# A hybrid SSM and attention block on eight cores: products of ones ahead of the first weights, and four pieces of work in another order

## The chip, the cores and the metric

The kernel runs on all 8 cores of one Trainium2 chip, one launch, each core with a program of its own data and the same instructions. The metric is the device time of the slowest core in microseconds (us). The cores share no data: each computes 128 of the 1024 tokens of the output, and what it needs of earlier tokens it computes again.

## The reference

One layer on x (1, 1024, 1024) in float32. All of it is in float32, and each core keeps to that by splitting operands into a high and a low part (fp32r) for the large products.

```
h = RMSNorm(x);  P = h @ W_in  -> z, xBC, dt, q, k, v
SSM heads : causal conv (4 taps) + SiLU on x/B/C, chunked scan with decays from dt,
            + d_skip * x, times SiLU(z), RMSNorm
attention : window of 128 (two chunks of 64), q/k RMSNorm, partial rotary, a sink per head
x = x + concat(ssm, attn) @ W_out
g, v = split(RMSNorm(x) @ W_ffn_in);  g = causal conv (3 taps) of g
x = x + (SiLU(g) * v) @ W_ffn_out          (D_FF = 2816)
```

## The kernel before, in words

All engines run programs of their own, written out by hand in order; they meet only at semaphores. SyncE (block.sync) issues every DMA. Weights come as units of 128 x 1024 float32 (512 KB), in the order of the list UNITS, into slots of raw; `unit(u)` waits until its slot's last user is done. Units 0 to 13 are the windows (k, v, C, q), then come the blocks (B, x), the late windows (z), W_out for attention and SSM, and the FFN's in FFN_ORDER. x itself comes in four chunks of 256 tokens: the one that holds the core's own tokens first (x_first), then `x_chunk(1)` to `x_chunk(3)` (1 MB each). Before the change `x_chunk(3)` stands between unit 7 and unit 8 (EARLY_SLOTS is 8).

**Start.** TensorE does `windows(p)`, p = 0 to 6, two units each, into PSUM banks pair_bank(p) that return after four pairs: `windows(6)` waits for `taken` 3, that is `take(2)` on VectorE (for p >= 4 in general `taken >= p - 3`). Between them stand `sum_x(i)` (sum of squares of chunk i) and `dt_chunk(i)`. For each chunk ScalarE squares it (`square_x`, L413) and makes the high part of h (`h_high`, L424 and L426); VectorE halves the squares (`halve_x`, L733 to L735) and makes the low part (`h_low`, L742, L744). VectorE's order at the end of this stage is invert_rms(1), halve_x(3), h_low(3), h_low(0), take(2), split_lo(0), take(3), ... The engine program of VectorE sets ones_r, a 128 x 128 tile of ones, as its third instruction (semaphore ones_set).

**Blocks.** For b = 0 to 9 `block_half(b, 0)` and `block_half(b, 1)` (L1328) multiply all 1024 tokens of h by one unit, in three passes (high x high, high x low, low x high). What belongs to the scan and to attention stands between and behind the halves. In each b TensorE does, as far as they are due: first half, `state(b - 4)` (L1353), `scores`, `turn_probs` for b = 5, 7, 9 (L1256; it waits for prob_done), second half, `scan_out(b - 4)` (L1377 to L1379), `turn_block(b - 1)` (L1339; waits for silu), `repeat_decays(b - 3)` (L1364), `values` for b = 5, 7, 9 (L1271; waits for probT_done). ScalarE in each b: copy_state, `silu_x(b - 1)` (L472), `copy_probT` for b = 5, 7, 9 (L456; waits for prob_turned), `exps` for b = 4, 6, 8 (L450), `conv_begin(b)` (L467), split_hi(b + 2), decay_exps(b - 3) (L478, L481). VectorE in each b: `take_half` twice (L891), tops, y_add, read_x(b - 3) (L916; waits for turned_x of turn_block(b - 1)), segments(b - 3) (L927), probs (L835), heads, mix_weights, then `convolve(b)` (L896, three taps); only for b = 9 does convolve stand ahead of read_x. After b = 9 TensorE goes on with `late_windows` and state(6), which waits for read_x(6).

**FFN.** For f = 0 to 21 (NF = 22) TensorE does `gate(f)` (L1150), `value(f + 4)` (L1435) while there is one, and `down(f - 4)` (L1461) (DOWN_LAG = 4); `turn_value(g)` (L1448) once for each group of four, after `copy_value(g)` on ScalarE (L517). Each unit of value and down is split ahead of its use: `split_hi` on ScalarE (L405) makes w_hi, then `split_lo` on VectorE (L719) makes w_lo. There are three buffers: a split waits until the product three splits back is done. TAIL is 17: up to f = 16 each f splits one unit of value and one of down; from f = 17 on AHEAD[f] names the down unit split before SiLU, and at f = 17 and f = 20 one more is split behind `hidden_high(f)`; f = 21 splits 20 and 21. In each f VectorE does `read_gate(f)` (L970), `hidden_low(f - 1)` (L995), `convolve_gate(f)` (L976), a split_lo, `hidden(f)` (L987) and, if due, one more split_lo. ScalarE does `conv_gate(f)` (L496), a split_hi, copy_value if due, `silu_gate(f)` (L501), a split_hi if due, `hidden_high(f)` (L507). FFN_ORDER sets the order of the units in DMA, of the splits, and must be TensorE's own.

Of the kernel before, what the change touches and what calls it, by code (L numbers as in the profile page):

```python
# [42 lines left out]
NF = D_FF // P  # L43
# [28 lines left out]
VALUES = [(g, i) for g in range(NG) for i in range(WIDTH[g] // P)]  # L72
DOWN_LAG = 4
TAIL = NF - 1 - GROUP
AHEAD = dict(zip(range(TAIL, NF), (NF - 8, NF - 6, NF - 5, NF - 4, NF - 2)))
FFN_ORDER = [("gate", 0)] + [("value", i) for i in range(GROUP + 1)]
for _f in range(1, NF + DOWN_LAG):
    if _f < NF:
        FFN_ORDER.append(("gate", _f))
    if _f + GROUP < NF:  # L80
        FFN_ORDER.append(("value", _f + GROUP))
    if _f >= DOWN_LAG:
        FFN_ORDER.append(("down", _f - DOWN_LAG))

WINDOWS = [("k", 0), ("k", 1), ("v", 0), ("v", 1), ("C", 0), ("C", 1)] + [("q", n) for n in range(8)]
# [88 lines left out]
def build():  # L174
# [179 lines left out]
    with ctx, nc.Block() as block:  # L354

        @block.sync
        def _(sp):
            def unit(u):
                if u == U_OUT:
                    sp.wait_ge(split_used, NB)  # L360
                    sp.dma_start(xe[:, :, :], xe_d).then_inc(xe_in, 16)
                if BEFORE[u] in SPLIT and slot(u) >= EARLY_SLOTS and u < U_OUT + SLOTS:
                    sp.wait_ge(split_used, NB)
                elif BEFORE[u] in SPLIT:
                    sp.wait_ge(w_lo_done, SPLIT.index(BEFORE[u]) + 1)
                elif BEFORE[u] is not None:
                    wait_used(sp, BEFORE[u])
                sp.dma_start(raw[slot(u)][:, :], w_d[u]).then_inc(raw_in[slot(u)], 16)  # L368

            def x_chunk(i):  # L370
                sp.dma_start(x_sb[:, chunk(i)], x_d[chunk(i)]).then_inc(x_in[i + 1], 16)  # L371

            sp.dma_start(vec[:, 0:NK], vec_d[:, 0:NK]).then_inc(gain_in, 16)
            for h in range(2):
                sp.dma_start(x_first[:, k_half[h]], x_d[chunk(0), :, k_half[h]]).then_inc(x_in[h], 16)
                unit(h)
            sp.dma_start(vec[:, NK:], vec_d[:, NK:]).then_inc(vec_in, 16)
            unit(2)
            sp.dma_start(posi[:, :], pos_d).then_inc(pos_in, 16)
            unit(3)  # L380
            x_chunk(1)
            unit(4)
            unit(5)
            x_chunk(2)
            sp.dma_start(wdt[:, :, :], wdt_d).then_inc(wdt_in, 16)
            sp.dma_start(cst[:, :], cst_d).then_inc(cst_in, 16)
            unit(6)
            unit(7)
            x_chunk(3)
            for u in range(EARLY_SLOTS, NU):  # L390
                unit(u)
            for n in range(2):
                cols = slice(n * 512, (n + 1) * 512)
                sp.wait_ge((o_left, o_right)[n], 1)
                sp.dma_start(out_d[:, cols], o[:, cols]).then_inc(out_stored, 16)
            sp.wait_ge(out_stored, 32)

        @block.scalar
        def _(act):
# [213 lines left out]
            for f in range(NF):  # L613
                if f:
                    conv_gate(f)
                if f < TAIL:
                    split_hi(SPLIT_NO["value", f + 1 + GROUP])
                else:
                    split_hi(SPLIT_NO["down", AHEAD[f]])
                if (f + 1) % GROUP == 0 and f + 1 < NF:  # L620
                    copy_value((f + 1) // GROUP)
                if f == 2:
                    act.wait_ge(rs_turned, 1)
                    nc.scalar.activation(token_rs[:, :], rs_ps[:, 0:1], ACT.Copy).then_inc(token_rs_done, 1)
                silu_gate(f)
                if 3 <= f < TAIL:
                    split_hi(SPLIT_NO["down", f - 3])
                if f == NF - 1:
                    split_hi(SPLIT_NO["down", f])
                hidden_high(f)  # L630
                if f in (TAIL, NF - 2):
                    split_hi(SPLIT_NO["down", AHEAD[f] + 1])

        @block.gpsimd
        def _(pool):
# [77 lines left out]
        def _(dve):  # L713
# [321 lines left out]
            for b in range(2 + NK):  # L1035

                if b == 3:
                    decay_sums()
                take_half(b, 0)
                if b == 1:  # L1040
                    c_convolve()
                if b == 2:
                    k_finish()
                if b == 3:
                    for a in range(3):
                        q_finish(a)

                if b == 0:
                    dve.wait_ge(k_ss, 1)
                    nc.vector.tensor_scalar(k_ms[:, :], k_sums_ps, 1.0 / HD, EPS, ALU.mult, ALU.add).then_inc(k_ms_done, 1)  # L1050
                take_half(b, 1)
                if b in (1, 2):
                    read_b(b - 1)
                if b == 1:
                    decays_end()
                if b == 3:
                    dve.wait_ge(q_ss, 1)

                    nc.vector.tensor_scalar(q_ms[:, :], q_sums_ps, HD * EPS, None, ALU.add).then_inc(q_ms_done, 1)
                if b in (4, 6, 8):  # L1060
                    tops((b - 4) // 2)
                if b >= 4:
                    y_add(b - 4)
                if b == 1 + NK:
                    convolve(b)
                if b >= 3:
                    read_x(b - 3)
                if b >= 3:
                    segments(b - 3)
                if b in (4, 6, 8):  # L1070
                    probs((b - 4) // 2)
                if b in (5, 7, 9):
                    heads((b - 5) // 2)
                if b >= 3:
                    mix_weights(b - 3)
                if b < 1 + NK:
                    convolve(b)
                if b == 0:
                    decays_begin()
                if b + 2 < NB:  # L1080
                    split_lo(b + 2)
# [33 lines left out]
            for f in range(NF):  # L1115
                if f:
                    read_gate(f)
                    hidden_low(f - 1)
                    convolve_gate(f)
                if f < TAIL:  # L1120
                    split_lo(SPLIT_NO["value", f + 1 + GROUP])
                else:
                    split_lo(SPLIT_NO["down", AHEAD[f]])
                hidden(f)
                if 3 <= f < TAIL:
                    split_lo(SPLIT_NO["down", f - 3])
                if f in (TAIL, NF - 2):
                    split_lo(SPLIT_NO["down", AHEAD[f] + 1])
                if f == NF - 1:
                    split_lo(SPLIT_NO["down", f])  # L1130
            hidden_low(NF - 1)
# [8 lines left out]
        def _(pe):  # L1140
# [310 lines left out]
            def down(f):  # L1451
# [11 lines left out]
                        ins.then_inc(left_made, 1)  # L1463
                ins.then_inc(split_used, 1)

            windows(0)
            sum_x(0)
            windows(1)
            windows(2)
            sum_x(1)  # L1470
            dt_chunk(0)
            dt_chunk(1)
            windows(3)
            windows(4)
            sum_x(2)
            dt_chunk(2)
# [6 lines left out]
            for b in range(2 + NK):  # L1483
                block_half(b, 0)
                if b == 0:
                    k_sums()
                if b == 1:
                    turn_v()
                if b == 2:
                    turn_k_rs()  # L1490
                if b in (2, 3):
                    b_times_c(b - 2)
                if b == 2:
                    sum_decays(0)
                if b >= 4:
                    state(b - 4)
                if b == 3:
                    for a in range(3):
                        q_pairs(a)
                if b in (4, 6, 8):  # L1500
                    scores((b - 4) // 2)
                if b in (5, 7, 9):
                    turn_probs((b - 5) // 2)
                block_half(b, 1)
                if b == 0:
                    turn_dt()
                if b == 1:
                    k_pairs()
                if b >= 4:
                    scan_out(b - 4)  # L1510
                if b >= 1:
                    turn_block(b - 1)
                if b == 2:
                    sum_decays(1)
                if b >= 3:
                    repeat_decays(b - 3)
                if b == 3:
                    q_sums()
                if b in (5, 7, 9):
                    values((b - 5) // 2)  # L1520
# [24 lines left out]
            for f in range(NF):  # L1545
                if f:
                    gate(f)
                if f == 1:
                    turn_token_rs()
                if f and f + GROUP < NF:  # L1550
                    value(f + GROUP)
                if f == 1:
                    turn_value(0)
                if f and f % GROUP == 0:
                    turn_value(f // GROUP)
                if f >= DOWN_LAG:
                    down(f - DOWN_LAG)
            for f in range(NF - DOWN_LAG, NF):
                down(f)
# [105 lines left out]
```

## Time and profile before

| what | us |
|---|---|
| timed, median of 2 runs | 403.97 (403.79 to 404.15) |
| profiled execution | 386.15 |
| its span, slowest core (6) | 384.6 |
| spans of the 8 cores | 380.7 to 384.6 |
| TensorE busy | 358.8 (93%) |
| VectorE busy | 255.5 (66%) |
| ScalarE busy | 190.4 (50%) |

The profile holds one execution; its times are those of the slowest core, from the first instruction to the last. Each row of a timeline says start, duration, engine and line, what is written and read, how many instructions are merged into it, and in brackets how long the engine stood idle before and what ended that. L numbers are lines of the kernel before.

### The profile page before, as it was taken

Reading aid. Unit: us, or ns where it says so; the run is one execution under the profiler, and the core shown is the slowest. Engines: PE = TensorE matmul, PEld = TensorE weight load, DVE = VectorE, ACT = ScalarE, POOL = GpSimd, SP = SyncE. Lnnn points to the kernel's source line nnn. Section 1 sums busy time; section 2 is a strip of 40 time slices with the busy share of each in tenths; the row PEclk is TensorE's granted clock in tenths of the full one; section 3 lists DMA queues with packets and bytes.
Section 4 is the critical chain, followed back from the end, with each engine's and each line's share of the span. In section 5 each row is a group of like instructions: output and inputs, shape, how many; then the busy total and the mean of one; then the engine's idle time right before and its main releaser. Section 6 shows DMA issues by size and latency. Waiting matters only on the chain.

```text
span 384.6 us, 7075 instructions; the slowest of 8 cores (380.7 to 384.6 us)
## 1 busy us (share of the span) xinstructions
PE 358.8 (93%) x2294; PEld 308.1 (80%) x2294; DVE 255.5 (66%) x456; ACT 190.4 (50%) x325; POOL 46.7 (12%) x57
## 2 busy tenths in 40 slices
PE   0997999999999999999999999999999999999983
PEld 0895888877688888877887899999887888889862
DVE  1589991969847677468747643237568878787664
ACT  2166841244433643275434472427656666666551
POOL 1000007300026122021202020303000000000000
PEclk9999999999999999999999999999999999999998
DMA  6999973101100110101010699999798899997001
GB/s 163 295 333 339 338 259 116 35 23 55 56 0 2 55 55 2 55 3 55 3 55 2 193 331 334 334 352 308 240 337 260 278 321 335 344 341 240 0 1 56
DMA packets 18324, 66.37 MB, mean 173 GB/s; under 512 B 2160, under 2 KB 2544, under 8 KB 17904
## 3 DMA queue, kind: packets, MB, share of 16 engines
q1 hardware_dynamic: 18288, 65.91, 52.2%
q8 instruction: 20, 0.33, 0.4%
q14 instruction: 16, 0.13, 0.1%
HBM read 65.38 MB, written 0.52 MB: 171 GB/s over the span
## 4 chain that ended last, share of the span: by engine, by line
PE 59%; DVE 12%; ACT 9%; issue 8%; DMA 5%; SPq 4%; DVEq 0%; ACTq 0%; POOLq 0%
PE ps_proj L1328 19%; PE ps_proj L1150 17%; PE ps_proj L1435 7%; DMA raw<-w 5%; PE ps_attn L1461 5%; DVE conv L896 4%; ACT w_hi L405 3%; PE ps_turn L1353 2%; DVE w_lo L719 2%; SPq L371 2%; ACT prob L450 2%; PE ps_turn L1339 1%; SPq L368 1%; PE ps_proj L1248 1%; ACT conv L467 1%
## 5 line engine op out<-in xcount | busy, mean ns | idle before, releaser
L1328 PE MATMUL ps_proj<-hT,w_hi 128*128 128x512 f32 x320 | 79.9, 402 | 0.0
L719 DVE TENSOR_TENSOR w_lo<-raw,w_hi 128x1024 fp32r<-128x1024 f32 x54 | 66.0, 1221 | 10.5 <-ACT w_hi L405 7.7
L1328 PEld LDWEIGHTS ps_proj<-hT,w_hi 128*128 128x128 f32 x320 | 58.8, 188 | 14.1 <-issue 1.1
L405 ACT ACTIVATE w_hi<-raw 128x1024 fp32r<-128x1024 f32 x54 | 56.5, 1045 | 4.2 <-DMA raw<-w 4.0
L896 DVE SCALAR_TENSOR_TENSOR conv<-pre,vec_sb,conv 128x1024 f32<-128x1024 f32 x30 | 43.7, 1456 | 6.0 <-ACT conv L467 3.5
L1150 PE MATMUL ps_proj<-x_sb,raw 128*128 128x136 f32 (+2 forms) x224 | 35.9, 321 | 10.5 <-DMA raw<-w 10.5
L1150 PEld LDWEIGHTS ps_proj<-h,raw 128*128 128x128 f32 x352 | 42.7, 190 | 2.0 <-issue 0.2
L1150 PEld LDWEIGHTS ps_proj<-x_sb,raw 128*128 128x128 f32 x224 | 32.5, 197 | 14.2 <-issue 11.9
L1150 PE MATMUL ps_proj<-h,raw 128*128 128x130 f32 x352 | 43.1, 275 | 0.0
L1328 PE MATMUL ps_proj<-hT,w_lo 128*128 128x512 f32 x160 | 40.7, 396 | 0.0
L1328 PEld LDWEIGHTS ps_proj<-hT,w_lo 128*128 128x128 f32 x160 | 30.1, 188 | 7.3
L1461 PE MATMUL ps_attn<-w_hi,hid 128*128 128x512 f32 x88 | 28.5, 405 | 3.2 <-DVE w_lo L719 3.2
L891 DVE TENSOR_TENSOR pre<-ps_proj,rs_x 128x512 f32<-128x512 f32 x20 | 13.7, 688 | 22.7 <-PE ps_proj L1328 22.4
L1435 PE MATMUL ps_proj<-w_hi,h2s 128*128 128x512 f32 (+1 forms) x96 | 25.6, 391 | 0.5 <-ACT w_hi L405 0.5
L976 DVE SCALAR_TENSOR_TENSOR cv<-gate,vec_sb,cv 128x128 f32<-128x128 f32 x44 | 15.5, 352 | 12.0 <-ACT cv L496 9.4
L467 ACT ACTIVATE conv<-pre,vec_sb 128x1024 f32<-128x1024 f32 x10 | 12.4, 1242 | 21.4 <-DVE pre L891 15.9
L472 ACT ACT_TABLE_LOAD x9 | 11.5, 1283 | 22.4 <-DVE conv L896 22.4
L1461 PEld LDWEIGHTS ps_attn<-w_hi,hid 128*128 128x128 f32 x88 | 15.7, 188 | 7.6 <-issue 4.6
L496 ACT ACTIVATE cv<-gate,vec_sb 128x128 f32<-128x128 f32 x22 | 10.8, 492 | 20.5 <-DVE gate L970 20.5
L1435 PEld LDWEIGHTS ps_proj<-w_hi,h2s 128*128 128x128 f32 x96 | 15.9, 188 | 2.8 <-issue 0.6
L659 POOL TENSOR_TENSOR Ce<-Ce,CT 128x260 f32<-128x260 f32 x8 | 8.0, 1005 | 68.7 <-ACT Ce L481 68.7
L1150 PE MATMUL ps_proj<-zy,raw 128*128 128x130 f32 x128 | 15.2, 276 | 0.0
(232 smaller groups left out, 542.2 us busy)
## 6 DMA issues: line engine op xcount, KB each, us to landing
raw<-w SPq DMA_DIRECT2D x114, 512.0 KB, 8.4
x_sb<-x SPq DMA_DIRECT2D x3, 1024.0 KB, 19.2
x_first<-x SPq DMA_DIRECT2D x2, 512.0 KB, 7.5
x_own<-x_ext SPq DMA_DIRECT2D x1, 520.0 KB, 5.0
out<-o SPq DMA_DIRECT2D x2, 256.0 KB, 3.1
cst_sb<-cst SPq DMA_DIRECT2D x1, 459.0 KB, 20.2
vec_sb<-vec SPq DMA_DIRECT2D x1, 145.0 KB, 9.7
S<-pos SPq DMA_DIRECT2D x1, 128.0 KB, 11.5
```

The lines of the kernel that those rows point to most:

```text
L405: nc.scalar.activation(w_hi[buf(n)][:, :], raw[slot(SPLIT[n])][:, :], ACT.Copy).then_inc(w_hi_done, 1)
L467: nc.scalar.activation(conv[b % 2][:, :], pre[:, SSM_CONV - 1:], ACT.Identity, bias=one("conv_b", b), scale=tap(b, SSM_CONV - 1)).then_inc ...
L472: nc.scalar.activation(conv[b % 2][:, :], conv[b % 2][:, :], ACT.Silu).then_inc(silu, 1)
L496: nc.scalar.activation(cv[f % 2][:, :], gate_sb[f % 2][:, HALO:], ACT.Identity, bias=one("ffn_b", f), scale=one("ffn_w", f * FFN_CONV + 2) ...
L719: nc.vector.tensor_tensor(w_lo[buf(n)][:, :], raw[slot(SPLIT[n])][:, :], w_hi[buf(n)][:, :].bitcast(F32), ALU.subtract).then_inc(w_lo_done, 1)
L891: nc.vector.tensor_tensor(pre[:, SSM_CONV - 1 + cols.start:SSM_CONV - 1 + cols.stop], pa[:, n, :], rs_x[:, cols], ALU.mult).then_inc(pre_d ...
L896: ins = nc.vector.scalar_tensor_tensor(conv[b % 2][:, :], pre[:, j:j + L], tap(b, j), conv[b % 2][:, :], ALU.mult, ALU.add)
L976: ins = nc.vector.scalar_tensor_tensor(cv[f % 2][:, :], gate_sb[f % 2][:, j:j + OWN], one("ffn_w", f * FFN_CONV + j), cv[f % 2][:, :], ALU ...
L1150: ins = mm(ps, raw[s][:, k * P:(k + 1) * P], tokens(k), start=k == 0, stop=k == NK - 1)
L1328: ins = mm(pa[:, n, :], weights[wt][:, k * P:(k + 1) * P], hT[:, k, part_, n * 512:(n + 1) * 512], start=k == 0 and wt == "hi" and part_ = ...
L1435: ins = mm(pa[:, 2 + g % 2, 0:width], h2s[:, k, part_, :], w[:, j * width:(j + 1) * width], start=i == 0 and wt == "hi" and part_ == 0 and ...
L1461: ins = mm(pu[:, o_, :], hid[f % DOWN_LAG][:, tok], w[buf(n_)][:, o_ * 512:(o_ + 1) * 512], start=f == 0 and n == 0, stop=last and n == 2)
```

## The change

TensorE waits for the tile of ones and multiplies it 19 times by itself (512 columns) ahead of `windows(0)`, into a bank that windows(3) starts afresh later. `windows(3)` goes ahead of `dt_chunk(1)`. The DMA of the last chunk of x goes behind units 8 and 9. `turn_probs` goes behind the second half of the block and scan_out. VectorE's read_x goes ahead of convolve, which alters its order for b = 9 only. down(0) goes behind gate(5), with its unit behind that of gate 5. In the end of the FFN, f = 17 splits three down units (14, 15, 16) instead of two, one of them ahead of hidden_high; f = 18, 19, 20 split 17, 18, 19, the extra split of f = 20 is gone, and the copy of the last group of values moves from f = 19 to the end of f = 17.

```
-AHEAD = dict(zip(range(TAIL, NF), (NF - 8, NF - 6, NF - 5, NF - 4, NF - 2)))
+AHEAD = dict(zip(range(TAIL, NF), (NF - 8, NF - 5, NF - 4, NF - 3, NF - 2)))
 for _f in range(1, NF + DOWN_LAG):
     if _f < NF:
         FFN_ORDER.append(("gate", _f))
+    if _f == DOWN_LAG + 1:
+        FFN_ORDER.append(("down", 0))
     if _f + GROUP < NF:
         FFN_ORDER.append(("value", _f + GROUP))
-    if _f >= DOWN_LAG:
+    if _f > DOWN_LAG:
         FFN_ORDER.append(("down", _f - DOWN_LAG))
@@ block.sync
-            x_chunk(3)
             for u in range(EARLY_SLOTS, NU):
+                if u == EARLY_SLOTS + 2:
+                    x_chunk(3)
                 unit(u)
@@ block.scalar, in the loop over f
-                if (f + 1) % GROUP == 0 and f + 1 < NF:
+                if (f + 1) % GROUP == 0 and f + 1 < TAIL:
                     copy_value((f + 1) // GROUP)
...
                     split_hi(SPLIT_NO["down", f - 3])
+                if f == TAIL:
+                    split_hi(SPLIT_NO["down", AHEAD[f] + 1])
                 if f == NF - 1:
                     split_hi(SPLIT_NO["down", f])
                 hidden_high(f)
-                if f in (TAIL, NF - 2):
-                    split_hi(SPLIT_NO["down", AHEAD[f] + 1])
+                if f == TAIL:
+                    split_hi(SPLIT_NO["down", AHEAD[f] + 2])
+                    copy_value(NG - 1)
@@ block.vector
+                if b >= 3:
+                    read_x(b - 3)
                 if b == 1 + NK:
                     convolve(b)
-                if b >= 3:
-                    read_x(b - 3)
...
-                if f in (TAIL, NF - 2):
+                if f == TAIL:
                     split_lo(SPLIT_NO["down", AHEAD[f] + 1])
+                    split_lo(SPLIT_NO["down", AHEAD[f] + 2])
@@ block.tensor
+            pe.wait_ge(ones_set, 1)
+            for _ in range(19):
+                mm(pa[:, 3, :], ones_r[:, :], over(ones_r[:, :], 4), start=True, stop=True)
             windows(0)
...
             dt_chunk(0)
+            windows(3)
             dt_chunk(1)
-            windows(3)
...
-                if b in (5, 7, 9):
-                    turn_probs((b - 5) // 2)
                 block_half(b, 1)
...
                 if b >= 4:
                     scan_out(b - 4)
+                if b in (5, 7, 9):
+                    turn_probs((b - 5) // 2)
...
+                if f == DOWN_LAG + 1:
+                    down(0)
                 if f and f + GROUP < NF:
                     value(f + GROUP)
...
-                if f >= DOWN_LAG:
+                if f > DOWN_LAG:
                     down(f - DOWN_LAG)
```

## Rows read from the trace of the kernel before

**Rows 1.** The page: TensorE's busy tenths in 40 slices; shares of the chain.

```profile
PE   0997999999999999999999999999999999999983
...
PE 59%; DVE 12%; ACT 9%; issue 8%; DMA 5%; SPq 4%; DVEq 0%; ACTq 0%; POOLq 0%
```

**Rows 2.** Windows: stretch, its us, busy (instructions) of PE, PEld, DVE, ACT, POOL; PEclk, DMA share, GB/s.

```profile
9.38:16.20 6.82, 6.81 (x22) 5.68 (x23) 3.48 (x7) 1.06 (x1) 0.00 (x0) 1.00 0.96 275
18.95:25.80 6.85, 6.85 (x33) 6.05 (x32) 5.53 (x9) 4.36 (x9) 0.00 (x0) 1.00 1.01 340
...
352.00:380.00 28.00, 24.27 (x149) 20.36 (x147) 19.45 (x39) 13.93 (x26) 0.00 (x0) 1.00 0.06 21
```

**Rows 3.** Timeline of TensorE, start: windows(0), windows(4), windows(6), first block.

```profile
9.39 9.27 PE L1150 MATMUL ps_proj<-x_sb,raw 128*128 128x256 f32 x32 [9.39 <-DMA raw<-w]
...
38.43 3.94 PE L1150 MATMUL ps_proj<-x_sb,raw 128*128 128x136 f32 x32 [1.14 <-DMA raw<-w]
...
49.08 3.97 PE L1150 MATMUL ps_proj<-x_sb,raw 128*128 128x136 f32 x32
52.80 1.42 PE L1328 MATMUL ps_proj<-hT,w_hi 128*128 128x512 f32 x5
```

**Rows 4.** Issue and landing: chunk 3 of x, then unit 9 (last row: us to landing).

```profile
11.88 5.19 SPq L371 DMA_DIRECT2D x_sb<-x  x1
...
37.10 2.01 ACT L413 ACTIVATE conv<-x_sb 128x1024 f32<-128x1024 f32 x2 [3.67 <-DMA x_sb<-x]
...
18.74 1.04 SPq L368 DMA_DIRECT2D raw<-w  x1
...
raw<-w SPq DMA_DIRECT2D x1, 512.0 KB, 20.9
```

**Rows 5.** Timeline of VectorE: halve_x(3) and take(2).

```profile
39.87 1.16 DVE L733 TENSOR_TENSOR conv<-conv 128x1024 f32<-128x1024 f32 x1
...
47.71 0.43 DVE L768 TENSOR_TENSOR bt<-ps_proj,rs_x 128x268 f32<-128x268 f32 x1
```

**Rows 6.** Timelines of TensorE and VectorE, b = 7 and b = 9.

```profile
170.15 1.06 PE L1256 MATMUL ps_proj<-cst_sb,prob 128*128 128x128 f32 x8 [0.70 <-DVE prob L835]
...
178.85 1.06 PE L1339 MATMUL ps_turn<-cst_sb,conv 128*128 128x128 f32 x8 [0.94 <-ACT conv L472]
...
213.76 1.06 PE L1339 MATMUL ps_turn<-cst_sb,conv 128*128 128x128 f32 x8
...
221.00 1.58 PE L1353 MATMUL ps_turn<-xall,bt 128*128 128x128 f32 x12 [0.76 <-DVE xall L916]
...
215.65 4.06 DVE L896 SCALAR_TENSOR_TENSOR conv<-pre,vec_sb,conv 128x1024 f32<-128x1024 f32 x3 [1.39 <-ACT conv L467]
219.63 1.22 DVE L916 TENSOR_TENSOR xall<-ps_turn,wx 128x1024 f32<-128x1024 f32 x1
```

**Rows 7.** Timelines: first down, second down (TensorE); split_lo of the second down (VectorE).

```profile
294.17 0.71 PE L1461 MATMUL ps_attn<-w_hi,hid 128*128 128x512 f32 x2 [0.70 <-DVE w_lo L719]
...
298.84 0.63 PE L1461 MATMUL ps_attn<-w_hi,hid 128*128 128x512 f32 x2
...
297.05 1.22 DVE L719 TENSOR_TENSOR w_lo<-raw,w_hi 128x1024 fp32r<-128x1024 f32 x1
```

**Rows 8.** Timelines of the end of the FFN, TensorE and then VectorE.

```profile
365.88 0.41 PE L1448 MATMUL ps_turn<-cst_sb,vsb 128*128 128x128 f32 x2 [0.96 <-ACT vsb L517]
...
373.19 0.70 PE L1461 MATMUL ps_attn<-w_hi,hid 128*128 128x512 f32 x2 [0.86 <-DVE w_lo L719]
...
376.44 0.71 PE L1461 MATMUL ps_attn<-w_hi,hid 128*128 128x512 f32 x2 [1.61 <-DVE w_lo L719]
...
359.02 1.23 DVE L719 TENSOR_TENSOR w_lo<-raw,w_hi 128x1024 fp32r<-128x1024 f32 x1 [1.51 <-ACT w_hi L405]
360.16 0.29 DVE L970 TENSOR_TENSOR gate<-ps_proj,rs_e 128x130 f32<-128x130 f32 x1
...
371.71 1.22 DVE L719 TENSOR_TENSOR w_lo<-raw,w_hi 128x1024 fp32r<-128x1024 f32 x1 [1.51 <-ACT w_hi L405]
372.86 0.28 DVE L970 TENSOR_TENSOR gate<-ps_proj,rs_e 128x130 f32<-128x130 f32 x1
```

## The prediction

> **What bounds the kernel now.** I read the page first, then the chain of waits, then the timeline of each engine in the six places that the diff touches, and last the landings of single DMAs. TensorE makes 59% of the chain that ended last, VectorE 12%, ScalarE 9%, DMA 5%, and TensorE's digit is 9 in nearly every slice between the first and the last two [rows 1]. So most of the span is one stream of matmuls, and time can only be had where this stream stands still; of the 28 us from 352 to 380 it is busy for 24.27 [rows 2]. Whatever shifts the start of a solid stretch shifts its end by as much. Four places remain: before 53 us, the attention iterations between 150 and 222, the first down at 294, and the end after 352. Times below are of core 6, the slowest.
>
> **1. Ones.** The first matmul starts at 9.39, when its weights land [rows 3]. The first 6.82 us of weights hold 22 matmuls of 256 columns, 6.85 us later on hold 33, and the granted clock is shown as 1.00 in both [rows 2]. So the first ones run at half pace (the lower level, 1.2 GHz, then 2.4), though the column doesn't say so; the engine had done nothing before. windows(0) with its 32 matmuls takes 9.1 us up to sum_x(0) and would take 6.85 at the later pace. So 19 products of ones that end before 9.39 give back at most 2.3 us. The Trainium skill has the same cause (TensorE: Matmul & The Clock Gate, Part 1): the throttled state is the default, and activity releases it; by that rule alone the sum would be 2.3 us lower. I take 0, because TensorE isn't what the first block waits for; see 2. The ones have 512 columns in one pass, as the blocks' matmuls, of which 5 take 1.42 us from 52.80 [rows 3], 0.28 us each at most and 0.57 at half pace. From about 1.7 all 19 end at 7.1 at the full pace, at 12.5 at the lower one; mixed, near the weights' landing. Bounds: 2.3 us gained, 3.1 lost.
>
> **2. Last chunk of x behind two weight units, and windows(3) ahead of dt_chunk(1).** The queue's DMAs land in the order of issue. Chunk 3 of x is issued at 11.88, and ScalarE, idle for 3.67 us, starts to square it at 37.10 when it lands; the second unit behind it is issued at 18.74 and lands 20.9 us later, at 39.6 [rows 4]. With the two units ahead, the bytes up to that point are the same, so the units land some 3 us earlier and chunk 3 at 39.6 instead of 37.0. Who waits for it? ScalarE squares it (2.0 us), VectorE's halve_x(3) follows (39.87 now), then h_low(3), h_low(0) and take(2), which ends at 48.14, all without a gap [rows 5]. New: 39.6 + 0.1 + 2.0 = 41.7, so halve_x(3) moves by 1.85 us and take(2) ends at 50.0. windows(6) must wait for take(2) (its PSUM bank). TensorE starts it at 49.08 now, by its own order [rows 3], so 0.85 us of the delay is slack and 1.0 us is not: windows(6) at 50.1, the first block at 53.8 instead of 52.80. TensorE's earlier arrival doesn't help: it takes 10.65 us from windows(4) (38.43) to windows(6) (49.08) [rows 3], and even at that old pace it would be there before 50.1. This is also why the ones and the swap of windows(3) with dt_chunk(1) count nothing: both only lengthen the wait before windows(6). **+1.0 us.** Bounds: if chunk 3 were not later at all, windows(6) could start at 48.2: 0.85 gained; if it were to land one unit later still (about 1.5 us, the spacing of units), 2.5 lost.
>
> **3. turn_probs behind the second half of the block.** At b = 7 TensorE waits 0.70 us for prob and starts at 170.15, then 0.94 us for ScalarE's silu before turn_block(6) at 178.85 [rows 6]. After the change the first wait is gone (prob is ready long before the half block ends), the half block ends 1.5 us earlier, and the silu is late instead: it is released by VectorE's convolution, which hangs on ScalarE's exps, not on TensorE. So turn_block(6) stays at 178.85. copy_probT stands behind the silu on ScalarE (178.5), after the new turn_probs at about 177.3, so it gets no wait. b = 9 has the same order: turn_block(8) at 213.76 [rows 6] follows a silu that hangs on the exps, too. At b = 5 there is one transpose; copy_probT(0) may wait 0.3 us on ScalarE, with nobody behind it soon. **0.** Bounds: 1.9 us gained (both waits, were the silu early too), 0.6 lost (ScalarE held twice).
>
> **4. read_x(6) ahead of the last convolution.** VectorE does 4.06 us of convolve(9) from 215.65 and only then read_x(6) at 219.63, for which TensorE stands 0.76 us before state(6) at 221.00 [rows 6]. The block that read_x needs is turned from 213.76, in 1.06 us (modelled end; the next matmul starts at 214.6), so it now runs at 214.7 to 215.9, inside the 1.39 us in which VectorE waits for ScalarE's conv (it pushes the convolution by 0.3 at most). segments(6), which follows, is 0.9 us earlier, and so is what hangs on it. TensorE goes on at 220.1 at the end of its windows. **-0.85 us**, carried through the solid stretch. Bounds: 0.97 and 0.
>
> **5. First down behind gate(5).** TensorE stands 0.70 us for w_lo of down(0) until 294.17, then does gate(5) (1.7 us), value(9), down(1) [rows 7]. Now gate(5) fills the wait; its weights were sent long before. The next to be late is w_lo of down(1), ready at 298.3 by VectorE's own order, against its use at 298.84 [rows 7]: only some 0.45 us of the 0.70 survives. **-0.45 us.** Bounds 0.70 and 0.
>
> **6. The end of the FFN.** Three waits of TensorE stand here: 0.96 us for vsb at 365.88, 0.86 for w_lo at 373.19, 1.61 at 376.44 [rows 8]. The split behind hidden(f) is dear: VectorE is idle for 1.51 us behind hidden(17) (from 357.5), splits at 359.02 to 360.25, and only then reads the next gate; and again behind hidden(20), idle 1.51 from 370.2, split at 371.71, read_gate(21) at 372.86 [rows 8]. Now f = 17 does three splits: down 15 moves ahead of hidden_high, so VectorE does it from 357.4 in the idle 1.51 us, and down 16 takes the old place (359.0), so read_gate(18) stays at 360.2. Each later iteration splits one ahead, and f = 20 has no extra split: read_gate(21) comes right behind hidden(20), at 370.1 instead of 372.86, **2.74 us** earlier. Is anything else late then? copy_value of the last group is ready at 359, so the 0.96 goes and TensorE runs ahead by 1 us; it would be done with down(19) at 372.8. w_lo of down(20) is ready at 373.4 (376.2 less 2.8). Buffers: the split of down 19, at about 367.6, needs down(16) used, which follows the turn of values at 365.88 [rows 8] and ends some 1.8 us behind it, now at 367.7 and 1 us earlier then: 0.9 us to spare. So down(20) starts near 373.6 instead of 376.44, and the 3.3 us behind it follow. **-2.8 us.** Bounds: 3.4 (all three waits) and 0 (a buffer is late each time).
>
> **Sum.** +1.0 + 0 + 0 - 0.85 - 0.45 - 2.8 = -3.1 us. The profiled execution took 386.15 us (span 384.6, 1.5 us around it), so it would take 383.0. The median of the timed runs, 403.97, is 17.8 us above it; nothing in the trace shows where those lie, so I carry the difference in us over: 403.97 - 3.1 = **400.9 us**, 0.8% less.
>
> **Rivals.**
> (a) The start counts in full: the warm TensorE and the earlier units reach the first block. For it: a wait for weights stands right there (1.14 us at 38.43, rows 3), and the first matmuls do run at half pace. Against: VectorE is without a gap from 39.87 to take(2) [rows 5]. It would give -2.3 instead of +1.0: 403.97 - 6.4 = 397.6. The clock rule of the Trainium skill named above (same page, same part) is this rival's.
> (b) The end doesn't give its gain: the freed chain is held by a buffer or by ScalarE, which now does two splits and a copy in f = 17. Only parts 2, 4 and 5 are left: -0.3, so 403.7. For it: each split waits for a buffer three back. Against: the 0.9 us to spare.
> (c) The slower one: chunk 3 of x lands much later than its bytes say, because its issue now stands behind the waits for slots of the two units. The chunk's issue took 5.19 us already [rows 4]. Place: ScalarE's square, then VectorE. Slack is 0.85 us at windows(6); beyond it each us of delay costs one, and against gains of 4.1 it decides when halve_x(3) is 4.1 + 0.85 = 5.0 us late, at a landing of 42.8 instead of 37.0. At 44.0 it gives +1.2: 405.2. Against: the issues are some 20 us ahead of the landings.
> (d) The change doesn't do what it says: TensorE stays slow at its first weights although ones ran. It costs nothing, by part 2: 400.9 as well.
>
> **How the numbers follow.** Forecast 0.72 (with d in it), (a) 0.10, (b) 0.15, (c) 0.03. The range goes from 398.4 (parts 2 and 6 at their lower bounds: -0.85 - 0.85 - 0.45 - 3.4 = -5.55) to 404.2 (b, and part 2 half a us worse) and leaves out (a) and (c). 2% is 8 us, about what a measurement of this kernel can tell from no change; no case reaches it, so faster 0.03, within 0.95, slower 0.02, for what I don't see.
>
> **What would show it.** The first matmul of weights at the same time, spaced 0.2 us from the start; ScalarE's square of the last chunk at about 39.6; a wait for VectorE's take before windows(6), and the first block 1 us later; turn_block(6) still behind its silu; no wait before state(6); no wait before down(0); at the end three waits gone but the one before down(20), read_gate(21) right behind hidden(20). It is wrong if the first block starts before 52.8, if new waits stand between 160 and 222, or if down(20) waits as long as now.

## The result, and the profile after

The changed kernel took **383.98 us** (median of 12 runs, 383.4 to 398.27), the kernel before, timed beside it, 386.11 us (median of 11 runs, 385.54 to 412.86). The ratio is 0.9952, with a 95% interval of 0.9938 to 0.9966: by this ratio a gain of 1.85 us (2.13 between the medians), clear of noise but under the 2% at which a change counts as faster. One thing is needed to read this: in some executions two cores or more ran at a lower granted clock and the execution took 8 us longer or more (one of the kernel before took 403.8 us with two cores at 0.92); both runs shown before the prediction were of that kind by their times, the ratios leave such runs out, and where an experiment's profile held such cores, only its other cores are read below.

So 400.9 us was missed by 17 us. The profiled executions, 386.15 us before and 383.09 after, differ by the 3.06 us that were forecast, but that agreement is partly chance, as the stages show. Mean over the eight cores of each profile, in us (read from the timelines of TensorE; "late windows" are those on zy of b = 9):

| stage | before | after | change | forecast |
|---|---|---|---|---|
| start of windows(6) | 48.2 | 49.7 | +1.5 | +1.0 |
| windows(6) to first block | 3.7 | 4.1 | +0.4 | 0 |
| first block to late windows | 163.6 | 163.7 | +0.1 | 0 |
| late windows to state(6) | 4.61 | 3.69 | -0.92 | -0.85 |
| gate(0) to down(1) | 30.41 | 30.05 | -0.36 | -0.45 |
| down(1) to gate(17) | 53.1 | 53.2 | +0.1 | 0 |
| gate(17) to down(20) | 24.47 | 21.75 | -2.72 | -2.8 |
| down(20) to the end | 7.1 | 6.7 | -0.5 | 0 |

From the first block to down(20) every core took 323.6 to 323.8 us before and 319.7 to 319.9 after: 3.9 us gone, 4.1 forecast. The start gave 1.9 us of it back (first block: mean 51.9 before, 53.8 after; latest core 52.94 and 55.09), 1.0 forecast: -3.9 + 1.9 = -2.0, beside the 1.85 measured. The last row holds the last matmuls and the landing of the output; on three cores of the profile before, the slowest among them, it took 7.9 to 8.2 us instead of 6.6, and that 1.6 us is no gain of the change: cores of e2, e4 and e12 have it as well (up to 8.3, 8.0 and 8.5 us).

The start, on core 3, now the slowest. Timeline of TensorE after (columns as in [rows 3]):

```profile
1.83 6.18 PE L1475 MATMUL ps_proj<-ones_r 128*128 128x512 f32 x19 [1.83 <-DVE ones_r L1005]
8.45 1.97 PE L1157 MATMUL ps_proj<-x_sb,raw 128*128 128x256 f32 x8 [0.43 <-DMA raw<-w]
11.39 5.61 PE L1157 MATMUL ps_proj<-x_sb,raw 128*128 128x256 f32 x24 [0.98 <-DVE x_sb L733]
...
45.79 1.07 PE L1293 MATMUL ps_turn<-x_sb,CT 128*32 128x256 f32 x16
49.78 5.56 PE L1157 MATMUL ps_proj<-x_sb,raw 128*128 128x136 f32 x32 [2.92 <-DVE bt L774]
55.09 2.12 PE L1335 MATMUL ps_proj<-hT,w_hi 128*128 128x512 f32 x8
```

The ones do what they say: 19 end at about 8.0, and the first eight products of weights take 1.97 us, 0.25 each; with the 24 behind them that is 7.58 us, where the 32 before took 9.27 [rows 3]. The 2.92 us at the end is the forecast wait for VectorE's take(2). But windows(6) behind it takes 5.56 us, and 3.94 or 3.97 in every group of its shape before [rows 3]. The windows view, core 3 and then core 6 (columns as in [rows 2]), says why:

```profile
49.00:56.00 7.00, 6.22 (x36) 6.11 (x37) 6.37 (x17) 3.18 (x4) 0.00 (x0) 0.76 0.60 195
...
49.00:56.00 7.00, 6.60 (x48) 6.03 (x45) 7.00 (x16) 3.06 (x4) 0.00 (x0) 1.00 0.77 246
```

On core 3 the granted clock is 0.76 from 49 to 56: half (1.2 GHz) for 3.4 of the 7 us, from 49.7 on, after TensorE had stood. On core 6 it is 1.00. There the same fall had come earlier, at windows(3), where time was to spare; TensorE of core 6:

```profile
31.82 5.61 PE L1157 MATMUL ps_proj<-x_sb,raw 128*128 128x136 f32 x32 [2.62 <-DMA raw<-w]
...
49.51 3.94 PE L1157 MATMUL ps_proj<-x_sb,raw 128*128 128x136 f32 x32 [0.40 <-DVE bt L774]
53.20 4.00 PE L1335 MATMUL ps_proj<-hT,w_hi 128*128 128x512 f32 x16
```

Of the eight cores, four fell at windows(3) (hidden: take(2) is later), two at windows(6) (not hidden: 5.2 and 5.3 us to the first block instead of 3.7), two not at all. The last chunk of x in ScalarE's and VectorE's timelines, core 3, beside [rows 4, 5]:

```profile
39.07 2.01 ACT L416 ACTIVATE conv<-x_sb 128x1024 f32<-128x1024 f32 x2 [5.61 <-DMA x_sb<-x]
...
41.18 1.23 DVE L739 TENSOR_TENSOR conv<-conv 128x1024 f32<-128x1024 f32 x1 [1.36 <-ACT conv L416]
...
49.10 0.43 DVE L774 TENSOR_TENSOR bt<-ps_proj,rs_x 128x268 f32<-128x268 f32 x1
```

Square 39.07 (39.6 forecast), halve_x(3) 41.18 (41.7), take(2) done at 49.5 (50.0): who waits for whom was read rightly here. The rest of the kernel, TensorE of core 3:

```profile
178.53 1.09 PE L1263 MATMUL ps_proj<-cst_sb,prob 128*128 128x128 f32 x8
181.28 0.96 PE L1346 MATMUL ps_turn<-cst_sb,conv 128*128 128x128 f32 x7 [1.67 <-ACT conv L475]
...
216.21 1.06 PE L1346 MATMUL ps_turn<-cst_sb,conv 128*128 128x128 f32 x8 [0.73 <-ACT conv L475]
...
296.47 0.72 PE L1468 MATMUL ps_attn<-w_hi,hid 128*128 128x512 f32 x2
...
299.98 0.70 PE L1468 MATMUL ps_attn<-w_hi,hid 128*128 128x512 f32 x2 [0.45 <-DVE w_lo L725]
...
374.96 0.70 PE L1468 MATMUL ps_attn<-w_hi,hid 128*128 128x512 f32 x2 [1.19 <-DVE w_lo L725]
```

Beside [rows 6 to 8]: the wait of 0.70 for prob is gone and stands before turn_block(6) instead (1.67, it was 0.94); at b = 9 a wait of 0.73 stands before turn_block(8), where the kernel before had 0.70 for prob at 206.02; the first down waits for nothing, the second 0.45; at the end one wait of three is left.

### The profile page after: what moved, and what is told of

Its sections match the earlier page's. It is cut to its first block, busy times and chain, and to the rows that moved or that the text cites. A ratio compares the mean times of both kernels' runs of the same rounds, so it can differ in the third digit from the quotient of the medians.

```text
span 381.5 us, 7114 instructions; the slowest of 8 cores (379.5 to 381.5 us)
## 1 busy us (share of the span) xinstructions
PE 364.1 (95%) x2313; PEld 312.4 (82%) x2313; DVE 255.4 (67%) x456; ACT 190.2 (50%) x325; POOL 46.7 (12%) x57
## 4 chain that ended last, share of the span: by engine, by line
PE 59%; DVE 13%; ACT 10%; issue 8%; DMA 8%; SPq 1%; DVEq 0%; ACTq 0%; POOLq 0%
PE ps_proj L1335 19%; PE ps_proj L1157 18%; PE ps_proj L1442 7%; DMA x_sb<-x 5%; PE ps_attn L1468 5%; DVE conv L902 4%; ACT w_hi L408 3%; DMA x_first<-x 2%; PE ps_turn L1360 2%; DVE w_lo L725 2%; PE ps_turn L1346 2%; ACT prob L453 2%; PE ps_proj L1255 1%; PE ps_proj L1278 1%; DVE hT L748 1%
```

## The experiments

The kernel before, timed beside them on the same chip, took 386.0 us with e1 to e4 (one run), 385.39 with e5, e8, e9 and e10 (one run), and 387.02 to 389.1 with e6, e7, e11 and e12 (four runs). Each edit is made to the kernel after, save in e8. "Fell" stands for: the granted clock went to half.

**e1: chunk 3 of x back in its place.**

```
                 unit(7)
+            x_chunk(3)
             for u in range(EARLY_SLOTS, NU):
-                if u == EARLY_SLOTS + 2:
-                    x_chunk(3)
```

> Theory (the late chunk of x costs the start, and the stand of TensorE before windows(6) costs a fall of its clock on top): with the chunk ahead of units 8 and 9 again, ScalarE squares it near 36.5 us, windows(6) waits for nothing, takes 3.9 us on every core, and the first block starts at 51 to 53 us on all cores instead of 53.2 to 55.1. Time 1.5 to 2.2 us under the changed kernel, some 0.990 of the kernel before. Rival (the start of the changed kernel is late by chance of the DMA, or by the ones): first block and time stay within 0.4 us of the changed kernel, 0.995.

Measured 381.26 and 383.85 us, against 386.0 before; in the second one core alone took 382.3 us at a clock of 0.987, the others 378.7 at most. Of cores 0 to 5 the first block starts at 51.7 on the mean (50.4 to 54.1), 2.1 us earlier than in the kernel after, and all have 3.7 us from windows(6) to it. So the late chunk costs about 2.1 us at the first block. Core 2, the latest, on TensorE:

```profile
33.17 5.61 PE L1156 MATMUL ps_proj<-x_sb,raw 128*128 128x136 f32 x32 [3.09 <-DMA raw<-w]
...
50.39 3.97 PE L1156 MATMUL ps_proj<-x_sb,raw 128*128 128x136 f32 x32
54.11 3.06 PE L1334 MATMUL ps_proj<-hT,w_hi 128*128 128x512 f32 x12
```

Here a wait for weights of 3.09 us and a fall of the clock behind it stand at windows(3), and with the chunk early they reach the block: no wait before windows(6). Cores 1, 4 and 5 have no wait there either: with the chunk early it is TensorE's own order, and the weights that it waits for at windows(3) and windows(4), that sets the block.

**e2: no ones.**

```
-            pe.wait_ge(ones_set, 1)
-            for _ in range(19):
-                mm(pa[:, 3, :], ones_r[:, :], over(ones_r[:, :], 4), start=True, stop=True)
             windows(0)
```

> Theory: windows(0) runs at half pace at first and takes 9 us again instead of 7.5, but windows(6) still waits for take(2), so the first block starts at the same time as in the changed kernel on cores without a fall of the clock, and the time is within 0.5 us of it (0.995 of before). Rival (the ones count in full): 2.3 us above the changed kernel, 1.001.

Measured 383.68 to 385.12 us in four runs, the kernel after 383.4 to 385.23 in its own: no difference. windows(0) takes 9.29 us again, and it doesn't matter, but the fall at windows(6) does. TensorE of core 2:

```profile
9.68 9.29 PE L1157 MATMUL ps_proj<-x_sb,raw 128*128 128x256 f32 x32 [9.68 <-DMA raw<-w]
...
50.57 5.62 PE L1157 MATMUL ps_proj<-x_sb,raw 128*128 128x136 f32 x32 [3.06 <-DVE bt L774]
55.93 1.42 PE L1335 MATMUL ps_proj<-hT,w_hi 128*128 128x512 f32 x5
```

Three cores fell there, one at windows(3): the fall at windows(6) needs no ones.

**e3: the end of the FFN as before.** AHEAD, the two splits at f = TAIL and copy_value of the last group go back.

```
-AHEAD = dict(zip(range(TAIL, NF), (NF - 8, NF - 5, NF - 4, NF - 3, NF - 2)))
+AHEAD = dict(zip(range(TAIL, NF), (NF - 8, NF - 6, NF - 5, NF - 4, NF - 2)))
...
-                if f == TAIL:
-                    split_lo(SPLIT_NO["down", AHEAD[f] + 1])
-                    split_lo(SPLIT_NO["down", AHEAD[f] + 2])
+                if f in (TAIL, NF - 2):
+                    split_lo(SPLIT_NO["down", AHEAD[f] + 1])
```

> Theory: the end of the FFN is worth what it measured between gate(17) and down(20), 21.75 us against 24.47. With the old split order the stretch takes 24.4 us again and the time is 2.6 to 2.8 us above the changed kernel, 1.002 of the kernel before. Rival (part of it is given back between down(20) and the end, or the time is spread by the output's DMAs): under 1.5 us above, 0.999 or less.

Measured 386.21 to 387.46 us in four runs (the kernel after: 383.98), and 24.5 us from gate(17) to down(20) instead of 21.75. The three waits are back, on TensorE:

```profile
366.82 0.41 PE L1451 MATMUL ps_turn<-cst_sb,vsb 128*128 128x128 f32 x2 [0.96 <-ACT vsb L520]
...
374.13 0.70 PE L1464 MATMUL ps_attn<-w_hi,hid 128*128 128x512 f32 x2 [0.87 <-DVE w_lo L722]
...
377.38 0.70 PE L1464 MATMUL ps_attn<-w_hi,hid 128*128 128x512 f32 x2 [1.62 <-DVE w_lo L722]
```

Part 6 is worth its 2.7 us, and rival (b) is out.

**e4: turn_probs ahead of the second half of the block.**

```
+                if b in (5, 7, 9):
+                    turn_probs((b - 5) // 2)
                 block_half(b, 1)
...
-                if b in (5, 7, 9):
-                    turn_probs((b - 5) // 2)
                 if b >= 1:
                     turn_block(b - 1)
```

> Theory: TensorE waits for prob (0.7 us) and less for the silu instead, from the first block to the late windows it takes 163.6 us either way; time within 0.2 us of the changed kernel, 0.995. Rival (the new order is worth its wait): 163.6 grows by 0.7 to 1.4 us and so does the time, 0.997 to 0.999.

Measured 383.11 to 385.15 us in four runs, and 163.6 to 163.8 us from the first block to the late windows, as in the kernel after on each core. TensorE of core 3 has its wait for prob again (beside [rows 6]):

```profile
171.27 1.06 PE L1263 MATMUL ps_proj<-cst_sb,prob 128*128 128x128 f32 x8 [0.71 <-DVE prob L841]
```

and the wait before turn_block(6) is 0.94 instead of 1.67: 0.7 us moved from one wait to the next.

**e5: the wait before windows(6) filled with ones.**

```
+                pe.wait_ge(rms_done, NCHUNK - 1)
+                for _ in range(12):
+                    mm(pu[:, 0, NCH:], ones_r[:, :], over(ones_r[:, :], 2), start=True, stop=True)
                 windows(6)
```

> The changed kernel with 12 products of ones (256 columns, some 1.3 us at the full clock) after dt_chunk(3), while TensorE would stand before windows(6). Theory (part of the start's loss is the clock that falls after the stand of 2.5 to 2.9 us): on every core windows(6) takes 3.9 us again instead of 5.4 to 5.6 on some, no core's first block starts after 54.5 us (55.1 on the worst core of the changed kernel), and the slowest core gains 0.5 to 1 us although cores with a short wait lose up to 1. Rival (windows(6) is long on those cores for another reason, its weights for one): it stays at 5.4 to 5.6 on some cores and everything is up to 1.3 us later.

Measured 382.35, 383.45 and 383.62 us. Windows(6) to the first block is 3.7 us on all eight cores, and the first block is at 52.9 on the mean, 54.1 on the latest core (53.8 and 55.1 in the kernel after). TensorE of core 2:

```profile
47.65 1.69 PE L1493 MATMUL ps_attn<-ones_r 128*128 128x256 f32 x12
50.42 3.94 PE L1157 MATMUL ps_proj<-x_sb,raw 128*128 128x136 f32 x32 [1.08 <-DVE bt L774]
54.12 3.06 PE L1335 MATMUL ps_proj<-hT,w_hi 128*128 128x512 f32 x12
```

VectorE's take(2) ends as late as it did (windows(6) waits for it here, too), but the ones cut TensorE's stand to 1.3 us at most, and no core falls there. Eight cores alone prove little: none fell at windows(3) either, where three stood 2.0 to 2.2 us with nothing to fill it. Of the 0.9 us in the mean, 0.4 is the fall (see the table); the chunk also landed 0.5 us earlier here, by the DMAs' own spread. On cores 1 and 2 the clock fell once near 116 us instead, and they took 1.5 us longer up to the late windows.

**e6: read_x behind the last convolution.**

```
-                if b >= 3:
-                    read_x(b - 3)
                 if b == 1 + NK:
                     convolve(b)
+                if b >= 3:
+                    read_x(b - 3)
```

> Part 4 alone undone in the kernel after: read_x(6) behind the last convolution. My theory (part 4 is worth what the trace of after says): from the late windows to state(6) 4.6 us again instead of 3.7, a wait of 0.76 us before state(6), and the time some 0.9 us above that of after (383.98), with the other stages as they are. Rival (the stage is closed by another wait, the read of x only takes its place): 3.7 to 4.0 us in this stage, and less than 0.5 us more in all.

Measured 4.60 or 4.61 us from the late windows to state(6) on every core, 3.69 in the kernel after: +0.92. The times (386.09 and 387.08 us, ratio to before 0.9962, interval 0.991 to 1.0014) are too coarse for it. TensorE and then VectorE of core 3:

```profile
220.54 1.58 PE L1360 MATMUL ps_turn<-xall,bt 128*128 128x128 f32 x12 [0.76 <-DVE xall L922]
...
219.18 1.22 DVE L922 TENSOR_TENSOR xall<-ps_turn,wx 128x1024 f32<-128x1024 f32 x1
```

**e7: first down ahead of gate(5).** The three places of FFN_ORDER and of TensorE's loop go back.

```
-                if f == DOWN_LAG + 1:
-                    down(0)
...
-                if f > DOWN_LAG:
+                if f >= DOWN_LAG:
                     down(f - DOWN_LAG)
```

> Part 5 alone undone in the kernel after: first down ahead of gate(5). My theory: from gate(0) to down(1) 30.4 us instead of 30.05, so 0.35 us more in all, which is below what the times can tell and must be read from the stage. Rival (w_lo of down(1) is late in any order, so that nothing was gained here): the stage is 30.05 us as in after.

Measured 30.31 to 30.43 us from gate(0) to down(1) (mean 30.35; 30.05 in the kernel after), and the next stage, to gate(17), 0.1 us shorter: part 5 is worth 0.2 to 0.3 us. The one time, 385.09 us, can't tell so little. TensorE of core 6, with the wait of [rows 7] again:

```profile
295.08 0.70 PE L1466 MATMUL ps_attn<-w_hi,hid 128*128 128x512 f32 x2 [0.70 <-DVE w_lo L723]
```

**e8: the ones alone, put into the kernel before.**

```
+            pe.wait_ge(ones_set, 1)
+            for _ in range(19):
+                mm(pa[:, 3, :], ones_r[:, :], over(ones_r[:, :], 4), start=True, stop=True)
             windows(0)
```

> The kernel before with the 19 ones alone. Theory: windows(0) takes 7.5 instead of 9.1 us, windows(4) waits longer for its weights (2.5 instead of 1.1 us), and the first block starts when it did: within 0.4 us of the kernel before, 0.999 to 1.001. Rival (the ones are worth 2 us): 0.995.

Measured 386.66 us in one run, against 385.39 in one of before (1.003, outside the 0.999 to 1.001 expected, but one run each); first block at 52.0 on the mean (before: 51.9). TensorE comes 1.9 us earlier to windows(1) on core 6 and loses it again, not at windows(4) as expected: it waits 1.8 to 3.0 us at about 31 for VectorE's CT, ahead of dt_chunk(1), and on six of eight cores the clock falls there, on none in the kernel before, whose stands there are 1.2 us at most. The windows view of core 6:

```profile
31.00:36.00 5.00, 4.67 (x34) 4.17 (x35) 4.79 (x10) 2.13 (x5) 0.00 (x0) 0.68 0.99 347
```

**e9: chunk 3 of x ahead of unit 8, the constants' DMA in the late place.**

```
-            sp.dma_start(cst[:, :], cst_d).then_inc(cst_in, 16)
             unit(6)
             unit(7)
+            x_chunk(3)
             for u in range(EARLY_SLOTS, NU):
                 if u == EARLY_SLOTS + 2:
-                    x_chunk(3)
+                    sp.dma_start(cst[:, :], cst_d).then_inc(cst_in, 16)
```

> The changed kernel with the last chunk of x ahead of units 8 and 9, as in the kernel before, and the constants (459 KB, not used before some 58 us) behind them. Theory: units 6 and 7, the chunk, and units 8 and 9 each land 1.4 us earlier than in the kernel before, so neither windows(4) nor take(2) is late: first block at 50.5 to 52 us on every core, time 0.988 to 0.990 of the kernel before. Rival (only the place of the chunk counts, VectorE's chain from the first chunk sets the rest): as with the chunk put back alone, first block up to 54 us on the worst core, 0.990 or more.

Measured 397.33 to 398.7 us, all with cores at a lower clock, so its time is open. On cores 0 to 3 of the profile the last chunk is squared from 33.7 on the mean, the first block starts at 51.3, 50.4 to 51.9, and the spans are 377.0 to 378.3 us, where the kernel after has 379.5 to 381.5 us.

**e10: e9, and chunk 1 of x ahead of unit 3.**

```
+            x_chunk(1)
             unit(3)
-            x_chunk(1)
```

> As the kernel with the late constants, and the second chunk of x one weight unit earlier. Theory (VectorE's chain starts with the landing of this chunk, 21.4 us, and is without a gap from its halving of the third chunk on): halve_x(2) and (3) start about 1.2 us earlier, and the first block 0.5 to 1.2 us earlier than there: 0.985 to 0.988 of the kernel before. Rival (TensorE or the DMAs then set the first block): no more than 0.2 us earlier than the kernel with the late constants.

Measured 380.19 us in one run, against 385.39; first block at 50.5 on the mean, 51.7 on the latest core, with 3.7 to 3.8 us from windows(6) to it on every core.

**e11: e10 once more, with more runs.** The same kernel.

> The kernel that was best so far (the change, with chunk 1 of x ahead of weight unit 3, chunk 3 of x ahead of unit 8, and the constants' DMA in the late place), once more for an interval. My theory: first block at 50 to 51 us on the latest core at 51.7, windows(6) to block 3.7 us on every core, 380.0 to 381.0 us in all against 385.4 to 386.4 for the kernel before, 0.986 of it. Rival (its one good time so far was chance, and the early chunk only moves the wait): first block at 51.5 to 54 and 381.3 or more, as with chunk 3 alone moved back.

Measured 381.01 and 382.66 us, ratio to before 0.984, interval 0.9781 to 0.9899, too wide to say on which side of 2% it lies. The first block is at 51.4 on the mean, between the theory's and the rival's figures, and at 54.1 on the latest core, where TensorE waited 2.17 us for the weights of windows(3), whose 32 products then took 5.60 us. ScalarE and then TensorE of core 2, with the chunk 4.9 us earlier than on core 3 of the kernel after:

```profile
34.21 2.01 ACT L416 ACTIVATE conv<-x_sb 128x1024 f32<-128x1024 f32 x2 [2.05 <-DMA x_sb<-x]
...
46.85 3.95 PE L1157 MATMUL ps_proj<-x_sb,raw 128*128 128x136 f32 x32 [0.35 <-DVE bt L774]
50.54 2.83 PE L1335 MATMUL ps_proj<-hT,w_hi 128*128 128x512 f32 x11
```

**e12: e11 without the ones.** The edit of e2, in e11.

> The kernel of e11_again without the products of ones. With x early the wait for VectorE before windows(6) is short, so this is the place where a warm TensorE could show. My theory (the ones are worth nothing, since windows(6) still waits for take(2)): the same time within 0.5 us, first block within 0.5 us of e11_again on the mean of the cores, though windows(3) to windows(5) start up to 2 us later. Rival (a) of the prediction (the start counts in full once VectorE isn't late): the first block 1.5 to 2.3 us later, and the time by as much.

Measured 380.84 to 382.87 us in five runs, ratio 0.9846, interval 0.9812 to 0.988: the time of e11. The first block is at 52.0 on the mean, 0.6 us later (0.5 allowed, 1.5 to 2.3 by the rival), and at 53.2 on the latest core, 0.9 us earlier. The reason expected is not what the trace shows: windows(6) waits for take(2) on no core here and on one in e11. The ones bring TensorE to windows(1) 1.65 us earlier (17.24 against 18.89, means) and to windows(6) only 0.4 (47.6 against 48.0): the rest goes in the waits for weights between. Even where VectorE isn't late, the ones show in no time.

## Why the prediction was wrong in its number and where its steps held

**The level failed, and with it the number.** The step "The median of the timed runs, 403.97, is 17.8 us above it; nothing in the trace shows where those lie, so I carry the difference in us over" took two runs for the kernel's level. The nine further runs of the kernel before had seven between 385.5 and 386.4 us. The profiled execution, 386.15, was the level; with it the same sum gives 383.0, 1 us from the 383.98 measured. The range, 398.4 to 404.2, had no term for it: it held only the sum's own uncertainty.

**Part 2, the start: the chain right, the price half.** Chunk, halve_x(3) and take(2) came within 0.5 us of the forecast on the slowest core. "+1.0" came out as +1.9 on the mean and +2.15 on the latest core. Two terms were missing. First, the sum was made for one core: core 6 had 0.85 us of slack and the latest chunk (squared at 37.10, mean 35.9). On the mean the square moved by 3.1 us (35.9 to 39.0) where 2.5 was forecast, and windows(6) by 1.5; on core 6 itself they moved by 1.7 and 0.4. Second, the stand that was foreseen before windows(6) was priced as time alone; its later cost, windows(6) at 1.2 GHz for part of its 32 products (+1.5 and +1.6 us on the two cores that fell, 0.4 on the mean), wasn't counted. That the late chunk is the cause is shown by e1 (the first block is 2.1 us earlier when the chunk goes back); that the fall hangs on the stand is shown by e8 (six falls once the stand at 31 us grew, none before) and by six profiles together (19 falls at windows(6) on the 27 cores that stood 2.2 us or more there, none on the other 21); e5 (the wait left, the stand cut, no fall there) agrees. The bound of 2.5 us did hold it.

The words "even at that old pace it would be there before 50.1" were right: TensorE was done at 46.8 on core 3. What they left out is what standing from there on does to the clock. The Trainium skill (TensorE: Matmul & The Clock Gate, HAM oscillation) has a kernel in which TensorE's clock falls in each wait for a DMA, so that the next matmuls start at the lower clock. The trace agrees, here for a wait for VectorE: 5.56 us in place of 3.94 behind a stand of 2.92. The prediction used that page for the first weights only.

**Part 1, ones: 0 forecast, 0 measured** (e2, e8, e12). In the kernel after it is for the reason given: the first block waits for VectorE's take(2), not for TensorE. In e8 and e12 it isn't: there the lead is lost in earlier waits, for VectorE's CT and for weights. What was missed is that an earlier TensorE stands longer, and falls, at windows(3). Rival (a) is out by e2, e8 and e12; rival (d) by the 1.97 us for the first eight products.

**Part 3, turn_probs: 0 and 0**; e4 shows the wait moved to turn_block(6), as forecast. **Part 4: -0.85 and -0.92**, shown by e6. **Part 5: -0.45 and -0.2 to -0.3**, shown by e7; the wait of 0.45 before the second down is the one that was named. **Part 6: -2.8 and -2.7**, shown by e3. Rival (c) didn't come: in the kernel after the chunk was squared by 40.3 at the latest, and its issue (at 18.29 on core 3) was some 20 us ahead.

So the sum of the parts behind the start was right to 0.2 us, the start was short by 0.9 to 1.1, and the gain was 1.85 instead of 3.1.

**What stays open.** Not every long stand led to a fall. In the six profiles with the late chunk that nothing filled (after, e2, e3, e4, e6, e7) TensorE stood 2.2 us or more before windows(6) on 27 cores, and the clock fell on 19 of them; the shortest stand with a fall was 2.25 us, the longest without one 3.37 us (core 5 after). By the Trainium skill (TensorE: Matmul & The Clock Gate, Part 1) the chip's watch over the engine's activity is free-running and isn't started by the kernel. That would fit stands of one length with either outcome; no run here tells it apart from another cause. The swap of windows(3) with dt_chunk(1) was not undone alone: with it TensorE waits for weights at windows(3) (1.82 us on core 3) instead of for CT (1.23 on core 6 before), and what that is worth by itself wasn't measured.

## What to carry to other kernels

Before a difference is put on a median, ask whether the profiled execution belongs to it: where two timed runs lie 4.6% above the profile, the level is as open as the change. Price a wait on TensorE twice, once as time and once as what the matmuls behind it cost at the lower clock, and look whether slack covers the second; a foreseen stand may be broken with idle products. And an engine sent ahead of what sets the pace only waits longer: here the whole change with the chunks of x ahead of weights and constants gave 1.6% (e11, interval 1.0 to 2.2), with the late chunk 0.5%, and warming TensorE gave nothing in either.

## What the runs showed of the hardware

**Stands.** The granted clock dropped to half for 3.4 us (6.8 in two records) around stands of TensorE of 1.7 us and more, at windows(3) as well as at windows(6), and once at the first weights (e9, core 3: 2.77 us between the ones and windows(0), which then took 8.83). The stand of 1.67 us before turn_block(6), new with the change, led to no fall in any profile that has it. No core of the kernel before, which stood 1.2 us at most there, fell between 16 us and 379.

**A fall without a stand.** On five cores (two of e5, one each of e8, e10 and e11) the clock fell between 112 and 117 us, without any stand over 0.42 us from 100 to 125. TensorE of e5, core 1, where the record of half the clock begins at 115.7:

```profile
112.29 1.85 PE L1233 MATMUL ps_attn<-cst_sb,qsq 128*128 128x2 f32 x16
114.06 0.24 PE L1237 MATMUL ps_attn<-cst_sb,qsq 128*32 128x1 f32 x8
114.24 5.55 PE L1335 MATMUL ps_proj<-hT,w_hi 128*128 128x512 f32 x16
```

The engine counts as busy for 2.1 us in 24 products of one or two columns, and the half block behind them takes 5.55 us where 16 such products take 4.00 (core 6 above, 53.20). Every kernel here does these products at this place, and most cores didn't fall; what decides wasn't tried.

**The column.** The granted clock reads 1.00 from the start of the span, although the first 32 products of weights take 9.27 us before [rows 3], 9.29 in e2 and 7.58 behind the ones; so ahead of the first change of the clock the column can't be trusted.

**The last transfer.** The end of the kernel, with the output's landing, took 1.6 us longer on three of eight cores of the profile before (cores of e2, e4 and e12 have it too), which moves the slowest core's span by nearly as much as the whole gain.
